# Root multiplied into the queries' x, one instruction per bank, products of ones in three places, and chunk 0 loaded later

## Chip, cores, metric

The kernel runs on the 8 NeuronCores of one Trainium2 chip, as one program with different data on each core. The metric is the device time in microseconds (us) of the slowest core.

## What is computed

One step of a two-layer decoder trunk: a prompt of 1024 tokens and 8 single new tokens (samples), all with 2048 features, in float32.

```python
# layer A: recurrent (RG-LRU)
xn = rmsnorm(x, g_pre); u, gate = split(xn @ w_in)            # 2048 -> 2 x 2048
conv = causal convolution of u over 4 taps
r = sigmoid(blockdiag(conv, w_r) + b_r); i = sigmoid(blockdiag(conv, w_i) + b_i)
a = exp(-8 * r * softplus(-lam)); h[t] = a[t] * h[t-1] + sqrt(1 - a[t]**2) * (i * conv)[t]
x = x + rmsnorm((h * silu(gate)) @ w_out, g_post)
# shared keys and values, once
k, v = split(rmsnorm(x, g_kv) @ w_kv)                          # 8 heads of 64 each
# layer B: sliding-window attention, window 128, 32 query heads of 64
xn = rmsnorm(x, g_pre); q, gate = split(xn @ w_qg)             # 2048 -> 2 x 2048
s = q . k / 8 + bias(distance); p = softmax over s and a sink per head; o = p . v
x = x + rmsnorm((o * silu(gate)) @ w_out, g_post)
```

Outputs are the new x, the recurrent layer's last states, and keys and values of the last window. `rmsnorm` multiplies by 1 / sqrt(mean of squares + 1e-6), per token; this factor is the "root" below.

## The kernel before

Features lie on the 128 partitions, tokens along the free axis, in 16 tiles (`KT`) of 128 features. Each core owns 128 tokens of the prompt and one sample. The recurrence needs every earlier token, so each core runs layer A's front over its own copy of up to 1026 token columns (`NT`), and from layer A's end on over 258 columns (`W1`: the block before its own, its own, the sample) or 130 (`W2`: its own and the sample).

Each float32 product is made from a rounded high part and a remainder, on both sides. ACT (or, in places, POOL) writes the high part, DVE or POOL the remainder. PE (TensorE) takes three passes: high by high, high by remainder, remainder by high. Where high part and remainder of the tokens lie side by side (2 x 130 columns), two passes give two halves of one bank, which have to be added (`paired_chunk`).

The stages, in PE's order:

1. Layer A's front, 8 blocks. `first_products` follows the tiles of x as they come in. Weights come as quarters (`raw`, three buffers, 256 KB each) on SP's queue; `high_quarters` on ACT rounds them (semaphore `w_hi`), POOL or DVE makes the remainder (`w_split`), PE counts what it has used (`w_used`). `gates` multiplies the convolution's result by the block-diagonal weights. PE does a block's gates between the products of the next block; those of the last block stand alone, behind its last products.
2. Layer A's output: 16 chunks of weights of 1 MB. All chunks of the rest, 72 in number, go through a ring of 4 buffers (`wraw`, `wsp`; `load_chunk` on SP, `high` on ACT or POOL, `low` on DVE; counts `c_hi`, `c_lo`, `c_used`, `c_read`). The outputs of layer A's earlier blocks were stored in DRAM (`y_s`) and are loaded again (`yh`, `yl`), on SP, behind chunk 0. The buffers of chunk 0 overlap with x of the first stage. In the last block ACT rounds chunk 0 (`high(0)`) between its last quarter and the convolution's rounding (`conv_hi`); DVE makes its remainder in two halves (`first_low`) between the steps of `input_gates`.
3. Keys and values, 8 chunks. PE first sums the squares of stage 2's output by a product with a tile of ones (`token_sum`); ACT takes the square root and DVE the reciprocal, and DVE and ACT make the new x (`x1`) tile by tile. `opening` takes the first three chunks together, tile by tile, as these come (`x1_lo`). Behind the fifth chunk PE sums the squares of x1; `r1` is the root for keys, values and queries. `XQ_TILES` says behind which of the eight chunks ACT and DVE split which tiles of the queries' x (`xq`, counts `xq_hi`, `xq_lo`); it isn't multiplied by the root.
4. Queries and gates, 32 chunks of 130 columns, with the attention of one group of heads spread behind them. PE waits for all 16 tiles of `xq` ahead of the first. DVE empties each chunk's bank: `add_parts` copies one half, adds the other, and a third instruction multiplies by `r1` (for queries also by 1/8). The softmax adds the bias from DRAM to the scores.
5. The output, 16 chunks of 130 columns, then root, residual and stores.

The order on each engine is the program's own, written out by hand; engines meet on semaphores. A wait stops its engine's whole queue, SP's too.

## Time and profile before

| | us |
|---|---|
| time, median of 2 runs (lowest to highest) | 962.38 (962.19 to 962.58) |
| the profiled execution's own time | 962.18 |
| its span, slowest core (core 2) | 960.4 |
| spans of all cores | 952.4 to 960.4 |

The profile shows one execution. A span runs from a core's first instruction to its last; the time holds some 1.8 us more. In its rows PE is the matrix product, PEld the load of weights beside it, DVE the vector engine, ACT the scalar engine, POOL GpSimd, SP the queue that issues most transfers; L480 is line 480 of the kernel. The granted clock of PE is given as a share of full speed, so 1.00 is 2.4 GHz and 0.50 is 1.2 GHz. Products are pipelined, so the duration of a single one overlaps with the next; the pace is read from a run of them.

### The profile page before, as it was taken

To read this page: it belongs to the slowest core of one execution; us is meant where nothing else is said; L and a number is where in the kernel's file an instruction comes from. 1 tells how busy PE (TensorE), PEld (TensorE's weight loads), DVE (VectorE), ACT (ScalarE), POOL (GpSimd) and SP (SyncE) were. 2 spreads that over 40 slices of the span, in tenths; PEclk is the share of its full clock that TensorE was granted. 3 is DMA by queue.
4 is the path that set the end of the run, shared out by engine and by line. 5 is a ranking of instruction groups with operands and counts; after the bars stand their busy time and mean duration, and the time that the engine had idled before them with its cause. 6 is when DMAs were issued, how large, how long until landed. Compare 5 with 4: busy or idle time off the path is not lost.

```text
span 960.4 us, 16107 instructions; the slowest of 8 cores (952.4 to 960.4 us)
## 1 busy us (share of the span) xinstructions
PE 918.7 (96%) x6608; PEld 900.7 (94%) x6608; DVE 644.0 (67%) x961; ACT 514.0 (54%) x816; POOL 293.1 (31%) x191
## 2 busy tenths in 40 slices
PE   5999999999999999999999979999799999999995
PEld 5999999999999999999999968999799888998995
DVE  6978493672762942943845947635987898889694
ACT  6843736436337336345345175635674675757571
POOL 1025273352361542532634410000101373433000
PEclk9999999999999999999999979999899999999998
DMA  9823054345243343322422493899178986676571
GB/s 243 240 77 102 20 112 109 74 106 107 64 114 90 89 113 71 103 77 55 106 66 65 114 328 127 259 157 306 50 269 220 294 268 217 224 239 222 178 240 45
DMA packets 45738, 143.13 MB, mean 149 GB/s; under 512 B 4493, under 2 KB 13637, under 8 KB 36192
## 3 DMA queue, kind: packets, MB, share of 16 engines
q1 hardware_dynamic: 34128, 126.10, 44.8%
q0 software_dynamic: 2064, 6.99, 4.2%
q10 hardware_dynamic: 9472, 9.01, 3.5%
q8 instruction: 52, 0.85, 0.4%
q14 instruction: 22, 0.18, 0.1%
HBM read 136.67 MB, written 9.61 MB: 152 GB/s over the span
## 4 chain that ended last, share of the span: by engine, by line
PE 79%; DVE 12%; ACT 4%; DMA 3%; issue 2%; POOL 1%; ACTq 0%; DVEq 0%; SPq 0%
PE ps L480 39%; PE ps L537 13%; PE ps L544 11%; PE ps L469 9%; PE ps L500 5%; DVE wsp L1230 4%; ACT wsp L782 1%; DMA wraw<-in_w_b 1%; DVE cv L1114 1%; DVE pp L1377 1%; DMA xland<-in_x_t 1%; DMA raw<-in_w_a 1%; POOL qsp L384 1%; PE ps L650 1%; DVE h L1211 0%
## 5 line engine op out<-in xcount | busy, mean ns | idle before, releaser
L480 PE MATMUL ps<-xh,qsp 128*128 128x342 f32 (+1 forms) x1856 | 349.0, 310 | 3.0 <-POOL qsp L384 2.9
L480 PEld LDWEIGHTS ps<-xh,qsp 128*128 128x128 f32 x1856 | 299.0, 189 | 3.4 <-POOL qsp L384 3.4
L384 POOL TENSOR_TENSOR qsp<-raw,qsp 128x512 fp32r<-128x512 f32 x116 | 194.9, 1689 | 304.6 <-ACT qsp L721 303.4
L480 PE MATMUL ps<-xl,qsp 128*128 128x342 f32 (+1 forms) x928 | 214.8, 310 | 0.0
L1230 DVE TENSOR_TENSOR wsp<-wraw,wsp 128x2048 fp32r<-128x2048 f32 x71 | 163.1, 2300 | 49.2 <-ACT wsp L782 48.0
L782 ACT ACTIVATE wsp<-wraw 128x2048 fp32r<-128x2048 f32 x71 | 135.7, 1913 | 90.4 <-PE ps L544 37.2
L480 PEld LDWEIGHTS ps<-xl,qsp 128*128 128x128 f32 x928 | 161.6, 189 | 0.0
L721 ACT ACTIVATE qsp<-raw 128x512 fp32r<-128x512 f32 x128 | 78.1, 625 | 135.6 <-PE ps L480 93.8
L537 PE MATMUL ps<-yh,wsp 128*128 128x258 f32 x768 | 142.1, 286 | 6.7 <-DVE yl L1306 4.9
L544 PE MATMUL ps<-xq,wsp 128*128 128x260 f32 x1024 | 129.5, 285 | 0.0
L544 PEld LDWEIGHTS ps<-xq,wsp 128*128 128x128 f32 x1024 | 124.4, 188 | 4.6 <-issue 4.5
L537 PEld LDWEIGHTS ps<-yh,wsp 128*128 128x128 f32 x768 | 120.6, 191 | 8.0 <-DVE yl L1306 5.3
L537 PE MATMUL ps<-yl,wsp 128*128 128x258 f32 x384 | 109.3, 285 | 0.0
L1151 DVE SCALAR_TENSOR_TENSOR cv<-ps,cv 128x342 f32<-128x342 f32 x48 | 24.7, 514 | 123.8 <-ACT ps L770 123.8
L469 PE MATMUL ps<-csp,gw 128*128 128x342 f32 x576 | 101.4, 325 | 5.2 <-issue 2.4
L469 PEld LDWEIGHTS ps<-csp,gw 128*128 128x128 f32 x576 | 93.6, 192 | 7.8 <-issue 3.6
L1114 DVE SCALAR_TENSOR_TENSOR cv<-u,prm,cv 128x1024 f32<-128x1024 f32 x48 | 75.9, 1582 | 0.7
L537 PEld LDWEIGHTS ps<-yl,wsp 128*128 128x128 f32 x384 | 73.6, 192 | 0.0
L418 POOL TENSOR_SCALAR pp<-pp,mx 128x256 f32<-128x256 f32 x32 | 47.2, 1487 | 74.0 <-DVE mx L1391 73.9
L544 PEld LDWEIGHTS ps<-y,wsp 128*128 128x128 f32 x512 | 61.6, 188 | 2.1 <-issue 2.1
L544 PE MATMUL ps<-y,wsp 128*128 128x260 f32 x512 | 62.3, 283 | 1.2 <-DVE gb L1467 0.7
L1096 DVE TENSOR_TENSOR u<-ps,rstd 128x342 f32<-128x342 f32 x48 | 21.7, 508 | 48.0 <-PE ps L480 48.0
(203 smaller groups left out, 947.5 us busy)
## 6 DMA issues: line engine op xcount, KB each, us to landing
wraw<-in_w_b SPq DMA_DIRECT2D x72, 1024.0 KB, 7.6
raw<-in_w_a SPq DMA_DIRECT2D x128, 256.0 KB, 3.7
xland<-in_x_t SPq DMA_DIRECT2D x16, 513.0 KB, 13.0
raw<-in_w_ri SPq DMA_DIRECT2D x16, 256.0 KB, 3.5
bias_blk<-bias_row ACTq DMA_DIRECT2D x8, 512.0 KB
biasb<-bias_blk POOLq DMA_DIRECT2D x4, 1024.0 KB, 13.4
y_s<-csp ACTq DMA_DIRECT2D x14, 258.0 KB, 4.8
x<-in_x_t POOLq DMA_DIRECT2D x1, 2064.0 KB, 39.0
```

What stands on the lines that cost most here:

```text
L384: pool.tensor_tensor(lo, raw[:, n % RAWQ, :], hi.bitcast(F32), ALU.subtract).then_inc(S["w_split"], 1)
L418: op = pool.tensor_scalar(e, e, mx[:, 5 + n % 2, hf:hf + 1], None, ALU.mult)
L469: op = pe.matmul(ps[:, RB_ + gate, 0:TG], gw[:, wp, gate, k, m * P:(m + 1) * P], csp[:, g % 2, xp, k, :], start=(k == 0 and n == 0), stop= ...
L480: op = pe.matmul(ps[:, bank + g, 0:c.stop - c.start], qsp[:, RANK[x] % NQ, wp, k % QK, :], x_part(xp, k, c), start=(k == 0 and n == 0), st ...
L500: op = pe.matmul(ps[:, 3 * tile + g, 0:TG], qsp[:, RANK[0, tile, j] % NQ, wp, k % QK, :], x_part(xp, k, grp(g)), start=(k == 0 and n == 0) ...
L537: op = pe.matmul(ps[:, chunk_bank(c), 0:W1], wsp[c % RING][:, wp, k, :], (yh, yl)[xp][:, k, :], start=(k == 0 and n == 0), stop=(k == KT - ...
L544: op = pe.matmul(ps[:, chunk_bank(c), 0:2 * W2], wsp[c % RING][:, wp, k, :], both[:, k].rearrange("p a n -> p (a n)"), start=(k == 0 and w ...
L721: act.activation(quarter_parts(n)[0], raw[:, n % RAWQ, :], ACT.Copy).then_inc(S["w_hi"], 1)
L782: act.activation(wsp[c % RING][:, 0], wraw[c % RING][:], ACT.Copy).then_inc(S["c_hi"], 1)
L1114: op = dve.scalar_tensor_tensor(out=v[:, 0:SEQ], in0=u[:, tap:tap + SEQ], scalar=col(R_CW + tap), in1=v[:, 0:SEQ], op0=ALU.mult, op1=ALU.add)
L1151: dve.scalar_tensor_tensor(out=cv[:, m, grp(g)], in0=ps[:, IB, 0:TG], scalar=1.0, in1=cv[:, m, grp(g)], op0=ALU.add, op1=ALU.mult)\
L1230: dve.tensor_tensor(wsp[c % RING][:, 1], wraw[c % RING][:], wsp[c % RING][:, 0].bitcast(F32), ALU.subtract).then_inc(S["c_lo"], 1)
```

## The change

Seven edits:

- SP issues chunk 0 when all quarters of stage 1 are rounded (`w_hi` at 144), in place of when PE has used the last wide tile (`w_used`). POOL, in place of ACT, rounds it, behind its last remainder of stage 1.
- `keep_clock` is new: products of the tile of ones with itself, 128 columns, into a bank that nobody reads at that time. 14 stand ahead of `first_products`, 8 ahead of the last block's gates, 19 behind the sum of squares that precedes the keys and values.
- DVE multiplies the own columns of all 16 tiles of x1 by `r1`, in one instruction (`xn`), behind the fifth chunk of stage 3. `xq` is split from `xn`: ACT waits for it (`xn_ready`).
- `XQ_TILES` moves all 16 tiles behind the sixth and the seventh chunk, 7 and 9.
- `add_parts` is one reduction over the two halves of the bank, with `c_read` on it; the multiplication by `r1` behind it is gone, for queries and gates.
- The factor 1/8 moves into the softmax's instruction, which computes (score + bias) x 1/8 in place of x 1.
- So the bias is held times 8, multiplied where it was copied out of PSUM.

```diff
--- before.py
+++ after.py
@@ -60,7 +60,7 @@
 CHUNKS = C_O2 + KT
 PPR = 4
 OPEN = 3
-XQ_TILES = [range(0), range(0), range(0), range(0, 4), range(4, 10), range(10, KT), range(0), range(0)]
+XQ_TILES = [range(0), range(0), range(0), range(0), range(0), range(0, 7), range(7, KT), range(0)]
 X1_GROUPS = [slice(0, 1), slice(1, 2), *[slice(n, n + 2) for n in range(2, KT, 2)]]
 SCALE_KV = [range(0), range(0), range(0), range(0, 3), range(3, 5), range(5, 6), range(6, 7), range(7, 8)]
 LOADS_AT_X = {0: 2, 2: 1, 4: 1, 6: 1, 9: 1, 11: 1, 13: 1, 15: 1}
@@ -194,6 +194,9 @@
     vT = sb("vT", [P, KVT, W1], where=z)
     th = sb("th", [P, 2, W2], where=z)
     sbias = sb("sbias", [2 * NB, 4, OWN], where=z)
+    zl = ExitStack()
+    xn = sb("xn", [P, KT, W2], where=zl)
+    zl.close()
     pT = sb("pT", [P, 2, 2, 2, 2, OWN], where=z)
     z.close()
     sb("o_place", [P, KT, W1])
@@ -236,7 +239,7 @@
              "wraw0 wraw1 wraw2 wraw3 c_hi c_lo c_used c_read o_sq o_acc norm_mm acc_ready xres_in x1_ready x1_hi x1_sq x1_lo xq_hi xq_lo x1_sum "
              "kv_out v_turned v_read kv_scaled cache_in bias_in0 bias_in1 sbias_in bias_ready s_done s_read negm p_exp p_ready p_turned "
              "pt_read o_done o_read th_ready silu_done q_ready smp_q smp_pe smp_dve smp_act y2_ready y2_hi y2_lo y_final y_out "
-             "setup_done diag_act rsum_ready o_gain eps_ready").split()
+             "setup_done xn_ready diag_act rsum_ready o_gain eps_ready").split()
     S = {n: ctx.enter_context(nc.semaphore(n)) for n in names}
     X_IN = [ctx.enter_context(nc.semaphore(f"x_in{k}")) for k in range(KT)]
     RAW = [S[f"raw{n}"] for n in range(RAWQ)]
@@ -340,7 +343,7 @@
                 n += 1
         for n in range(n, BLOCKS * BQ):
             load_quarter(n)
-        sp.wait_ge(S["w_used"], used(BLOCKS - 1, 1))
+        sp.wait_ge(S["w_hi"], BLOCKS * BQ)
         load_chunk(0)
         for m in range(2):
             sp.wait_ge(S[f"y_out{m}"], 16 * (BLOCKS - 1))
@@ -382,6 +385,8 @@
             hi, lo = quarter_parts(n)
             pool.wait_ge(S["w_hi"], n + 1)
             pool.tensor_tensor(lo, raw[:, n % RAWQ, :], hi.bitcast(F32), ALU.subtract).then_inc(S["w_split"], 1)
+        pool.wait_ge(S["w_used"], used(BLOCKS - 1, 1))
+        high(0)
         pool.wait_ge(S["w_used"], BLOCKS * 4 * NQ)
         high(1)
         pool.wait_ge(S["y_ready"], 2 * BLOCKS)
@@ -435,6 +440,11 @@
 
     @block.tensor
     def _(pe):
+        def keep_clock(bank, count):
+
+            for _ in range(count):
+                pe.matmul(ps[:, bank, 0:P], ones[:], ones[:], start=True, stop=True)
+
         def token_squares():
 
             pe.wait_ge(S["ones_ready"], 1)
@@ -513,6 +523,8 @@
                 pe.wait_ge(S["x_lo"], k + 1)
                 pair(k, range(2, 3))
 
+        pe.wait_ge(S["ones_ready"], 1)
+        keep_clock(IB, 14)
         first_products()
         for segment in SEGMENTS[1:]:
             for x in segment:
@@ -574,6 +586,7 @@
             pe.wait_ge(S["o_sq"], count * KT)
             pe.matmul(ps[:, bank, 0:w], ones[:], sq[:, (KT - 1) % 4, 0:w], start=False, stop=True).then_inc(S["norm_mm"], 1)
 
+        keep_clock(1, 8)
         for s in range(6):
             gates(BLOCKS - 1, s // 2, s % 2)
 
@@ -595,6 +608,7 @@
         for c in range(OPEN, KT):
             whole(c, chunk)
         token_sum(1, W1, SCORE_BANK)
+        keep_clock(IB, 19)
 
 
         def x1_tile(k):
@@ -777,8 +791,6 @@
             act.wait_ge(WRAW[c % RING], 16 * (c // RING + 1))
             if c >= RING:
                 act.wait_ge(S["c_used"], c - RING + 1)
-            if c == 0:
-                act.wait_ge(S["w_used"], used(BLOCKS - 1, 1))
             act.activation(wsp[c % RING][:, 0], wraw[c % RING][:], ACT.Copy).then_inc(S["c_hi"], 1)
 
         def y_high(i, m):
@@ -837,7 +849,6 @@
                 high_quarters(r + 7)
                 store(i - 1, 1)
                 high_quarters(r + 12)
-                high(0)
                 conv_hi(i, 0)
                 conv_hi(i, 1)
                 gate_tanh(i, 0)
@@ -905,8 +916,10 @@
                 root_of(r1[:], ps[:, SCORE_BANK + 1, 0:W1], 2)
             if n == OPEN:
                 act.wait_ge(S["x1_sum"], 1)
+            if n == OPEN + 2:
+                act.wait_ge(S["xn_ready"], 1)
             for k in XQ_TILES[n]:
-                act.activation(xq[:, k, 0, :], x1[:, k, OWN:W1], ACT.Copy, scale=prm[:, k, R_BPRE:R_BPRE + 1]).then_inc(S["xq_hi"], 1)
+                act.activation(xq[:, k, 0, :], xn[:, k, :], ACT.Copy, scale=prm[:, k, R_BPRE:R_BPRE + 1]).then_inc(S["xq_hi"], 1)
         act.wait_ge(S["kv_scaled"], 2 * KVT)
         act.dma_start(t["o_k"], kT[:, :, OWN:W1]).then_inc(S["kv_out"], 16)
         act.dma_start(t["o_v"], vT[:, :, OWN:W1]).then_inc(S["kv_out"], 16)
@@ -1049,7 +1062,7 @@
                 dve.wait_ge(S["tab_in"], 32)
                 dve.memset(tab[NBUCKET:NBUCKET + 1, :], 1.0).then_inc(S["tab_ready"], 1)
         dve.wait_ge(S["bias_mm"], 1)
-        dve.tensor_copy(brow, ps[0:NH, RB_, 0:BW]).then_inc(S["bias_sb"], 1)
+        dve.tensor_scalar(brow, ps[0:NH, RB_, 0:BW], float(HD) ** 0.5, None, ALU.mult).then_inc(S["bias_sb"], 1)
         dve.wait_ge(S["mask_in"], 64)
         dve.wait_ge(S["const_in"], 16)
         own.step(dve.tensor_scalar(nsks[:], nsks[:], -1.0, None, ALU.mult))
@@ -1308,7 +1321,7 @@
 
         def xq_low(k):
             dve.wait_ge(S["xq_hi"], k + 1)
-            dve.scalar_tensor_tensor(out=xq[:, k, 1, :], in0=x1[:, k, OWN:W1], scalar=prm[:, k, R_BPRE:R_BPRE + 1], in1=xq[:, k, 0, :].bitcast(F32),
+            dve.scalar_tensor_tensor(out=xq[:, k, 1, :], in0=xn[:, k, :], scalar=prm[:, k, R_BPRE:R_BPRE + 1], in1=xq[:, k, 0, :].bitcast(F32),
                                      op0=ALU.mult, op1=ALU.subtract).then_inc(S["xq_lo"], 1)
 
         def times_r0(tiles):
@@ -1358,6 +1371,9 @@
                 low(C_KV + n + RING)
             if n == OPEN:
                 inverse_root(r1[:], 4)
+            if n == OPEN + 1:
+                dve.tensor_tensor(xn[:], x1[:, :, OWN:W1], r1[:, OWN:W1].unsqueeze(1).broadcast_to([P, KT, W2]), ALU.mult)\
+                    .then_inc(S["xn_ready"], 1)
             for m in SCALE_KV[n]:
                 scale_kv(m)
             for k in XQ_TILES[n]:
@@ -1374,7 +1390,7 @@
             if n >= PPR:
                 dve.wait_ge(S["p_turned"], n - PPR + 1)
             for e in range(2):
-                op = dve.tensor_tensor_reduce(pp[:, n % PPR, e, :], score_part(n, e), biasb[:, g % 2, e * 4 + n % 4, :], 1.0, NEG,
+                op = dve.tensor_tensor_reduce(pp[:, n % PPR, e, :], score_part(n, e), biasb[:, g % 2, e * 4 + n % 4, :], HD ** -0.5, NEG,
                                               ALU.add, ALU.max, mx[:, 0, e:e + 1])
             op.then_inc(S["s_read"], 1)
             dve.wait_ge(S["s_read"], n + 1)
@@ -1399,7 +1415,7 @@
         def sample_max(g):
             dve.wait_ge(S["smp_pe"], 3 * g + 1)
             dve.wait_ge(S["sbias_in"], 32)
-            own.link(dve.tensor_tensor_reduce(sp_[:], ps[0:2 * NB, SB, 0:OWN], sbias[:, g, :], 1.0, NEG, ALU.add, ALU.max, sx[:, 0:1]))
+            own.link(dve.tensor_tensor_reduce(sp_[:], ps[0:2 * NB, SB, 0:OWN], sbias[:, g, :], HD ** -0.5, NEG, ALU.add, ALU.max, sx[:, 0:1]))
             own.link(dve.scalar_tensor_tensor(out=sx[:, 1:2], in0=sx[:, 0:1], scalar=-1.0, in1=nsks[:, g:g + 1], op0=ALU.mult, op1=ALU.min))
             dve.tensor_tensor(sx[:, 2:3], sx[:, 1:2], nsks[:, g:g + 1], ALU.subtract).then_inc(S["smp_dve"], 1)
 
@@ -1430,8 +1446,8 @@
         def add_parts(out, c):
 
             psum = ps[:, chunk_bank(c), 0:2 * W2]
-            own.link(dve.tensor_copy(out, psum[:, W2:2 * W2]))
-            own.link(dve.tensor_tensor(out, psum[:, 0:W2], out, ALU.add))
+            dve.tensor_reduce(out, psum.rearrange("p (a n) -> p n a", a=2), mybir.AxisListType.X, ALU.add).then_inc(S["c_read"], 1)
+            dve.wait_ge(S["c_read"], c + 1)
 
         gate, silus = 0, 0
 
@@ -1458,14 +1474,10 @@
                     dve.wait_ge(S["s_done"], 4 * (g - 1))
                 s = q[:, g % 2, p % 4, :]
                 add_parts(s, c)
-                dve.scalar_tensor_tensor(out=s, in0=s, scalar=HD ** -0.5, in1=r1[:, OWN:W1], op0=ALU.mult, op1=ALU.mult).then_inc(S["c_read"], 1)
-                dve.wait_ge(S["c_read"], c + 1)
                 dve.sem_inc(S["q_ready"], 1)
             else:
                 s = gb[:, g % 2, p % 4, :]
                 add_parts(s, c)
-                dve.tensor_tensor(s, s, r1[:, OWN:W1], ALU.mult).then_inc(S["c_read"], 1)
-                dve.wait_ge(S["c_read"], c + 1)
                 dve.sem_inc(S["gs_ready"], 1)
                 gate += 1
             for g, b in enumerate(Q_DONE):
@@ -1488,7 +1500,6 @@
             c = C_O2 + n
             dve.wait_ge(S["c_used"], c + 1)
             add_parts(o[:, n, 0:W2], c)
-            dve.sem_inc(S["c_read"], 1)
             if n:
                 add_squares(n - 1, KT, KT - 1, W2)
             if n == KT - 1:
```

## Rows read from the trace of the kernel before

**Rows 1.** the page: head; engines' busy us, share, instructions.

```profile
span 960.4 us, 16107 instructions; the slowest of 8 cores (952.4 to 960.4 us)
...
PE 918.7 (96%) x6608; PEld 900.7 (94%) x6608; DVE 644.0 (67%) x961; ACT 514.0 (54%) x816; POOL 293.1 (31%) x191
```

**Rows 2.** PE's waits: who, releaser: us in total, times, longest.

```profile
PE ps L480 <- POOL qsp L384: 2.9, 1, 2.9
...
PE ps L658 <- DVE ob L1416: 2.1, 2, 1.6
```

**Rows 3.** PE at the keys' first tile: start, us, instruction, idle, releaser.

```profile
678.43 0.58 PE L537 MATMUL ps<-yh,wsp 128*128 128x258 f32 x1 [4.91 <-DVE yl L1306]
```

**Rows 4.** stretches: engines' busy us, PE's granted clock, DMA share, GB/s.

```profile
554.00:557.00 3.00, 2.75 (x12) 2.65 (x12) 0.00 (x0) 1.06 (x1) 0.20 (x1) 0.50 1.03 326
670.00:680.00 10.00, 4.96 (x30) 4.15 (x30) 7.04 (x13) 5.13 (x10) 0.00 (x0) 0.81 0.50 191
680.00:700.00 20.00, 20.00 (x157) 20.00 (x157) 17.14 (x28) 12.92 (x32) 2.65 (x4) 0.92 0.28 68
```

**Rows 5.** the chain that ended last, from 545: start, us, what.

```profile
545.35 6.86 DMA raw<-in_w_a
...
552.94 1.27 POOL qsp L384
...
554.25 2.95 PE ps L480 x12
...
597.12 75.16 PE ps L537 x624
```

**Rows 6.** landing of the last two raw quarters, then of chunk 0.

```profile
DMA to landing us min/median/max: 3.3/5.1/6.9
...
DMA to landing us min/median/max: 10.2/10.2/10.2
```

**Rows 7.** timelines of DVE, ACT, POOL and PE around the last gates.

```profile
545.26 5.94 DVE L1114 SCALAR_TENSOR_TENSOR cv<-u,prm,cv 128x1024 f32<-128x1024 f32 x3
...
555.94 1.91 ACT L782 ACTIVATE wsp<-wraw 128x2048 fp32r<-128x2048 f32 x1 [3.08 <-DMA wraw<-in_w_b]
...
570.15 1.90 POOL L378 TENSOR_SCALAR wsp<-wraw 128x2048 fp32r<-128x2048 f32 x1 [15.95 <-DMA wraw<-in_w_b]
...
573.68 3.57 PE L469 MATMUL ps<-csp,gw 128*128 128x342 f32 x18 [0.79 <-DVE cv L1151]
```

**Rows 8.** timeline of PE on core 5, the last gates' products.

```profile
554.57 6.86 PE L469 MATMUL ps<-csp,gw 128*128 128x342 f32 x36 [1.85 <-issue]
...
567.98 2.16 PE L469 MATMUL ps<-csp,gw 128*128 128x342 f32 x12 [0.30 <-ACT h L768]
```

**Rows 9.** timeline of PE, products with the tile of ones.

```profile
63.67 2.25 PE L453 MATMUL ps<-h,ones 128*128 128x128 f32 x18
```

**Rows 10.** DVE's remainders of the keys' tiles alone, one stretch.

```profile
679.40:692.50 13.10, 6.69 (x15) 0.86 0.00 1
```

**Rows 11.** timeline of PE, its first products.

```profile
11.04 3.48 PE L500 MATMUL ps<-xh,qsp 128*128 128x342 f32 x12 [11.04 <-DVE qsp L1013]
```

**Rows 12.** timeline of DVE ahead of the queries' stage.

```profile
710.77 1.76 DVE L1290 RECIPROCAL r<-r 128x258 f32<-128x258 f32 x1
...
721.64 1.68 DVE L1311 SCALAR_TENSOR_TENSOR xq<-x,prm,xq 128x130 fp32r<-128x130 f32 x6
723.76 2.29 DVE L1230 TENSOR_TENSOR wsp<-wraw,wsp 128x2048 fp32r<-128x2048 f32 x1 [0.44 <-ACT wsp L782]
```

**Rows 13.** queries' stage as a stretch; DVE's groups (busy us, mean ns).

```profile
727.10:884.50 157.40, 153.63 (x1244) 142.86 (x1244) 132.51 (x303) 102.78 (x190) 65.94 (x40) 1.00 0.77 241
...
L1461 DVE SCALAR_TENSOR_TENSOR q<-q,r 128x130 f32<-128x130 f32 x16 | 5.5, 346 | 0.5
L1434 DVE TENSOR_TENSOR q<-ps,q 128x130 f32<-128x130 f32 x16 | 4.7, 294 | 0.6
L1433 DVE COPY q<-ps 128x130 f32<-128x130 f32 x16 | 4.6, 285 | 0.0
```

## Prediction

> **What bounds the kernel now.** I read the page's first part, then the waits of TensorE (PE), then the chain that ended last around each of PE's long waits, then the timelines of the other engines there. The page shows PE busy for 918.7 of 960.4 us [rows 1]. So nothing off PE counts, unless PE waits for it, and there are three ways to gain: fill or shorten PE's 41.7 idle us, run it at 2.4 GHz where it was granted 1.2, or give it less to do. The change gives it no less of the model's own products. Two waits of PE bear on the change directly: 2.1 us in two pieces for DVE in the queries' stage [rows 2], and 4.9 us in one piece, up to 678.43, for the first tile of x ahead of the keys and values [rows 3]. The granted clock tells where more is lost: 0.50, the lower level, in 554 to 557, and 0.81 and 0.92 in the stretches from 670 to 700 [rows 4]. Each of these follows idle time of PE.
>
> The chain around 545 to 560 shows why PE was idle there [rows 5]. The last quarter of the first weights is issued at 545.35 and takes 6.86 us to land; POOL splits it at 552.94 for 1.27 us; PE starts it only at 554.25 and, at the lower clock, takes 2.95 us for 12 products. Behind it lies chunk 0 of the next weights, issued 0.4 us later on the same queue: it lands 10.2 us after its issue [rows 6], while the two raw quarters at that place took 3.3 and 6.9 us. Then ACT: it rounds chunk 0 from 555.94 to 557.85, and only after that the convolution's result, which DVE had finished at 551.20 [rows 7]. So the last gates wait for a chunk that nobody needs yet. On core 2, the slowest, the gates' products end at 577.25 [rows 7]. Core 5 never fell to the lower clock there; its gates ran from 554.57 to 570.14, 15.6 us [rows 8].
>
> **The change part by part.** The sum is for core 2, against the profiled execution's own 962.2 us: 960.4 of span and 1.8 around it. The median of the runs shown, 962.4, is the same thing.
>
> *Chunk 0 later, rounded on POOL.* SP now holds chunk 0 back until the last quarter is rounded. That quarter then travels alone: 545.35 + 3.3 = 548.7; rounding and hand-over to POOL 0.7 (552.21 to 552.94), split 1.27: ready at 550.7. PE wanted it at 551.3 (554.25 less the 2.9 us it waited [rows 2]). So PE doesn't stop, stays at 2.4 GHz and ends these 12 products at 12 x 0.120 = 1.4 us, near 552.9. The price of 0.120 for one product 258 wide is 75.16 us / 624 [rows 5]. The convolution's rounding on ACT now starts at 551.2 rather than 557.85, so the gates' operands are there by about 553. Eight products of ones stand in PE's queue between. Nine such products (18 passes, as each is done in two) took 2.25 us [rows 9], 0.25 each, so 2.0 us: gates start at 554.9. With core 5's 15.6 us they end at 570.5, not 577.25: **6.7 us gained**. What is moved also has a queue behind it. On SP the reload of the earlier outputs (both halves) and chunks 1 to 3 are queued behind chunk 0's new wait: all start 3.7 us later. The gates' 15 us cover that; if the transfers were the limit already, 3.7 us of the gain would go. On POOL nothing waits behind the rounding, which costs 1.90 us for such a chunk [rows 7]. On DVE the halves of chunk 0's remainder stand between the steps of the gates: a late chunk 0 stops the gates there. Issued at 549.4, it lands at 559.6 if it takes as long as before (10.2) and at 553.1 if it takes the 3.7 us by which it followed the raw quarter (555.94 less 552.21); I take the middle, 556.4, rounded at 558.3. DVE wants it near 558, so it costs nothing; at the late end it costs about 3 us. Bounds: 3 to 7.5 us gained.
>
> *Nineteen products of ones ahead of the keys and values.* 19 x 0.25 = 4.75 us in a gap of 4.9, so PE is free just as the tile comes. The clock then stays up. After the wait PE lost half of 680 - 678.43 and 0.08 x 20 us, 2.4 us of full-speed work [rows 4]. The tiles behind it come at 15 in 13.1 us, 0.87 us each [rows 10], and PE takes 9 x 0.120 = 1.08 us for one, so they only hold it at the first two or three, about 1 us in all. **1.2 us gained**; bounds 0 (each product 5% longer than the gap allows, or the clock falls anyway) to 2.4.
>
> *Fourteen products of ones at the start.* They take 3.5 us at 2.4 GHz or at most 7 at 1.2, and start when the ones are written, within the first 1 us; PE's first real product starts at 11.04, and its 12 took 3.48 us [rows 11] where 12 gate products of the same width took 2.16 on core 5 [rows 8]. That is 1.3 us to be had. But at least 3 us are idle again ahead of 11.04, and after 2.9 idle us at 551.3 the clock was down [rows 2, 4]. I take **0**; bounds 0 to 1.3.
>
> *Root multiplied into x.* All 16 tiles of the queries' x now wait for the root, and lie in the last two places of the keys' and values' stage: 7 and 9. Up to the seven, DVE's load stays level: nine remainders fewer at 0.28 (1.68 us for 6) [rows 12], 2.5, against one multiplication of 2080 columns, about 2.3 (the two-input remainder of 2048 takes 2.29). The nine are the trouble. In that place DVE takes the next chunk's remainder from 723.76, as soon as ACT has rounded it, to 726.05 [rows 12], scales one tile of 258 columns (some 0.3) and then makes nine remainders: 2.5 us, up to 728.9. PE ends the keys' and values' products at 727.1, the start of the queries' stage [rows 13], and its first product of that stage waits for all 16 tiles. Before, the last six were done at 723.3. ACT's new wait for the multiplied x stands behind its rounding of a chunk, and only x's own roundings queue behind it; DVE takes the nine later than ACT gives them. **1.8 us lost**; bounds 1 to 3.
>
> *Banks emptied by one instruction.* A queries' chunk cost DVE 0.285 for a copy, 0.294 for an addition and 0.346 for the multiplication by the root [rows 13], 0.93 in three instructions, each waiting for the one before; a gate's chunk has the same pattern (16 and 16 chunks). Now one reduction reads 260 numbers from the bank. No row shows a reduction. Below, it can't be cheaper than the copy of 130, 0.285; above, the dearest rate in this trace is DVE's reciprocal, 1.76 us for 258 columns [rows 12]. The nearest row is an addition of two inputs over 2048 columns, 2.29 [rows 12], 1.1 ns a column: 0.29 for 260 and a fixed part, as the copy's 0.285 for 130 shows about 0.15. I take 0.45: 0.48 less per chunk, 15 us of DVE's 132.5 in that stage [rows 13]. PE sees only its waits there: 2.1 us for DVE [rows 2]. **1.5 us gained**, bounds 0 to 3. The 16 last chunks have two instructions turned into one; PE sees that where it enters the output's products and at the very end, twice about 0.3: **0.6 gained**.
>
> The Trainium skill speaks against this edit: VectorE: DVE Perf Modes, Rules for kernel authors, calls `tensor_reduce` the slowest DVE operation and advises restructuring, though its tier table gives it one element a cycle, as for any operand in PSUM. No row here shows a reduction, so the trace can't say. By that tier the estimate stays 0.45; by the warning the fourth rival below comes nearer.
>
> *Bias held times 8.* The factor takes the place of a constant in instructions that exist anyway; a copy at the start becomes a multiplication of the same size. Nothing either way; no wait is added.
>
> Sum: 6.7 + 1.2 - 1.8 + 1.5 + 0.6 = 8.2, so 962.2 - 8.2 = **954.0 us**. The metric is the slowest core, and the others lie up to 8 us below [rows 1]; core 5 has little to gain at the gates, but core 2's forecast still ends above its old 952.4, so I add nothing.
>
> **The rivals.** (1) *Chunk 0 is late, or the queue behind it is the limit.* For it: 10.2 us to land before, and the reloads still right behind it on the queue. Against: the raw quarter no longer lies ahead. It keeps 3 of the 6.7 us: 957.7. (2) *The clock is held at the start as well and DVE's relief takes all of PE's waits there.* For: PE does run for some us at the start; against: the idle time after it. 954.0 - 1.3 - 1.5 = about 951. (3) *The products of ones don't do what they are for*, and the clock falls in all places, while they stand in PE's way: nothing at the keys, and 1.5 us lost at the gates, and the multiplied x costs 3: 958. (4) *Slower: the reduction makes DVE the bound of the queries' stage.* DVE is idle 157.4 - 132.5 = 24.9 us there, and loses some 29 us of old instructions (32 x 0.9): 54 us for 32 reductions. From 1.68 us each DVE decides, and each 0.1 us more costs 3.2. A reciprocal's rate, 1.8, gives about 958; from 2.1 on the kernel is slower than before, and at 2.4 us the time is 954 + 32 x 0.72 + 1.5 = about 979. For: the two numbers of a sum lie far apart in the bank; against: the additions and copies of this trace run at 1.1 ns a column. The Trainium skill's warning above speaks for it too.
>
> **How the numbers follow.** Chances: forecast 0.57; (1) 0.17; (2) 0.13; (3) 0.08; (4) 0.05. The bounds of the terms carry the forecast itself from about 950 to 957. To leave out no more than 2 in 10 the range takes in (1) to (3) with a spread of their own: 947 to 961. A measurement of this kernel can tell about 2% from no change; that is 943 and 982. The best end of all terms together is 954.0 - 0.8 - 1.2 - 1.3 - 0.8 - 1.5 = 948, so faster by over 2% has 0.03; rival (4) at its far end gives slower 0.02; the rest, 0.95, is within 2%.
>
> **What would show it.** Right: no wait of PE for POOL ahead of the last 12 products of the first stage; ACT's rounding of the convolution straight behind DVE's; gates ending near 570; a granted clock of 1.00 from 560 to 690; a new wait of PE of about 1.8 us for DVE's remainders at the head of the queries' stage; one reduction of about 0.45 us per chunk. Wrong: the gates stopped by DVE's wait for POOL's rounding of chunk 0; a reduction over 1 us; the lower clock at the first real products (expected), or none (rival 2).

## The result, and the profile after

The changed kernel takes 956.09 us (median of 9 runs, 954.78 to 957.95) against 962.84 of the kernel before on the same chip: ratio 0.9928, interval 0.9918 to 0.9939, so 0.7% less time. The forecast was 954.0 in a range of 947 to 961. The total is 2 us off, and that it is so close is in part luck: on core 2 the output stage was off by 3.9 us and the queries' stage by 2.4 the other way; they are taken apart below. In the experiments some executions, and in the last four all, had cores at a lower granted clock: times of experiments 1 to 8 are medians of the executions without it, and in 9 to 12 I compare ratios within the batch and stages on cores 0 and 1 up to 880 us, which were not disturbed there.

The page of the profiled execution (956.7 us; its slowest core is core 4):

```profile
span 954.8 us, 16179 instructions; the slowest of 8 cores (946.9 to 954.8 us)
...
PE 927.9 (97%) x6690; PEld 910.2 (95%) x6690; DVE 630.4 (66%) x882; ACT 512.2 (54%) x815; POOL 295.2 (31%) x192
```

PE is busy for 9.2 us more than in [rows 1], though the span is 5.6 us shorter: the products of ones are counted. DVE has 79 instructions less (both pages show the slowest core, core 2 before and core 4 here). The forecast was made for core 2, so I stay with it: 960.4 before, 954.4 after.

The last gates on core 2: first the stretch from their first product to their last (the columns of [rows 4]), then the waits of PE from 550 to 600.

```profile
555.70:571.25 15.55, 13.32 (x77) 11.44 (x76) 9.61 (x17) 13.30 (x25) 1.91 (x1) 1.00 0.98 302
```

```profile
PE ps L549 <- DVE wsp L1243: 5.1, 3, 2.5
PE ps L479 <- DVE cv L1164: 1.3, 3, 0.8
PE ps L479 <- ACT h L782: 0.9, 2, 0.6
PE ps L549 <- DVE yl L1230: 0.6, 1, 0.6
```

The wait for POOL of [rows 2] is gone, the clock is 1.00 where [rows 4] had 0.50, and the gates take core 5's 15.6 us [rows 8]. They end at 571.25, not 577.25 [rows 7]. But the first line is new in its size: PE now waits 5.1 us for the remainders of chunks 1 and 2 in the output stage, where the same line of the kernel before had 1.2 us in three pieces. This is what stands ahead of those waits, POOL and DVE and ACT in time order, as start, duration, instruction, idle time and releaser:

```profile
557.20 1.91 POOL L381 TENSOR_SCALAR wsp<-wraw 128x2048 fp32r<-128x2048 f32 x1 [4.82 <-issue]
573.73 2.48 POOL L381 TENSOR_SCALAR wsp<-wraw 128x2048 fp32r<-128x2048 f32 x1 [14.62 <-DMA wraw<-in_w_b]
```

```profile
576.24 2.29 DVE L1243 TENSOR_TENSOR wsp<-wraw,wsp 128x2048 fp32r<-128x2048 f32 x1 [1.81 <-POOL wsp L381]
...
581.56 2.56 DVE L1216 SCALAR_TENSOR_TENSOR cv<-cv,h 128x1368 f32<-128x1368 f32 x2 [2.87 <-ACT h L870]
584.04 2.29 DVE L1243 TENSOR_TENSOR wsp<-wraw,wsp 128x2048 fp32r<-128x2048 f32 x1
```

```profile
576.96 1.91 ACT L794 ACTIVATE wsp<-wraw 128x2048 fp32r<-128x2048 f32 x1 [3.85 <-DMA wraw<-in_w_b]
578.88 1.28 ACT L870 ACT_TABLE_LOAD   x1
580.18 2.02 ACT L870 ACTIVATE h<-h 128x1368 f32<-128x1368 f32 x2
```

```profile
578.59 0.39 PE L549 MATMUL ps<-yh,wsp 128*128 128x258 f32 x1 [2.31 <-DVE wsp L1243]
...
586.38 0.39 PE L549 MATMUL ps<-yh,wsp 128*128 128x258 f32 x1 [2.47 <-DVE wsp L1243]
```

Read it from the waits back. Chunk 1's remainder (DVE, 576.24) comes straight behind POOL's rounding (573.73), and POOL had been idle for 14.62 us until the chunk landed; the same rounding started at 570.15 before [rows 7]. So chunk 1 comes 3.6 us later while the stage that needs it begins 6 us earlier. Chunk 2's remainder (584.04) stands on DVE behind L1216, which waited 2.87 us for ACT's square roots, and these stood on ACT behind the rounding of chunk 2, for whose transfer ACT had sat idle for 3.85 us. One queue of transfers, two waits of PE.

The transfers were late, not their issue. SP issued chunks 1 to 3 from 554.56 on, 3.0 us earlier than before; its rows for the chunks behind chunk 0, first the kernel before, then this one:

```profile
557.60 39.82 SPq L332 DMA_DIRECT2D wraw<-in_w_b  x7
```

```profile
554.56 40.84 SPq L335 DMA_DIRECT2D wraw<-in_w_b  x7
```

What stands ahead of chunk 1 on that queue starts with chunk 0, issued at 550.60 where it had been 545.72. From there to POOL's rounding of chunk 1 it is 23.1 us now and was 24.4 before.

Core 2 kept the clock at 1.00 throughout. Core 4, the slowest, did not: behind its own wait of 1.7 us for chunk 1's remainder it reads

```profile
580.00:588.00 8.00, 7.41 (x49) 7.41 (x50) 6.29 (x8) 4.72 (x4) 0.00 (x0) 0.79 0.50 186
```

and core 1 has 0.79 from 584 to 588 and 0.93 from 588 to 600. Their output stages are 2.1 and 3.5 us longer than before, and their waits from 550 to 600 for remainders and for the last tiles 1.0 and 2.5 us; the 1 us left on each is, by this estimate, the clock's.

The keys' first tile: the products of ones, then the first product behind them (to set beside [rows 3]); below it two of the stretches of [rows 4].

```profile
671.34 4.40 PE L446 MATMUL ps<-ones 128*128 128x128 f32 x38
676.41 0.39 PE L549 MATMUL ps<-yh,wsp 128*128 128x258 f32 x1 [0.67 <-DVE yl L1319]
```

```profile
670.00:680.00 10.00, 8.66 (x65) 7.60 (x65) 7.86 (x15) 7.07 (x16) 0.00 (x0) 1.00 0.27 98
680.00:700.00 20.00, 20.00 (x169) 20.00 (x168) 18.08 (x25) 13.95 (x29) 2.66 (x4) 1.00 0.24 80
```

The queries' stage: PE's waits from 716 to 885, the stretch (to [rows 13]), and the reduction for the queries (busy us, mean ns).

```profile
PE ps L556 <- DVE xq L1324: 1.6, 1, 1.6
PE ps L654 <- POOL pp L423: 0.2, 1, 0.2
```

```profile
725.86:879.33 153.47, 153.24 (x1242) 142.82 (x1244) 120.29 (x242) 101.81 (x189) 65.04 (x39) 1.00 0.80 248
```

```profile
L1449 DVE TENSOR_REDUCE q<-ps 128x130 f32<-128x260 f32 x16 | 6.8, 423 | 3.9 <-PE ps L556 3.9
```

One wait of 1.6 us is new, at the head, and all the others but 0.2 us are gone. They had been more than the 2.1 us of [rows 2], 3.7 us with these two:

```profile
PE ps L640 <- ACT pT L934: 1.3, 3, 0.9
PE ps L631 <- DVE mx L1377: 0.3, 1, 0.3
```

Core 2 is a good case. Over the eight cores the queries' stage is 0.2 to 6.2 us shorter, 3.2 in the mean, and 1.3 on core 4. Cores 0, 3 and 6 of the changed kernel still wait for ACT's turned probabilities (1.4, 1.9 and 0.6 us); core 3:

```profile
PE ps L654 <- ACT pT L947: 1.9, 1, 1.9
```

At the start, the products of ones and the first real ones (to [rows 11]):

```profile
0.99 5.11 PE L446 MATMUL ps<-ones 128*128 128x128 f32 x28 [0.99 <-POOL ones L365]
10.86 3.27 PE L510 MATMUL ps<-xh,qsp 128*128 128x342 f32 x12 [4.76 <-DVE qsp L1026]
```

By stage, on core 2 (first to last product of each, or the wait between two):

| | before | after | difference | forecast |
|---|---|---|---|---|
| end of the gates | 577.25 | 571.25 | -6.0 | -6.7 |
| output stage | 95.2 | 99.1 | +3.9 | 0 |
| its end to the end of keys and values | 55.0 | 54.1 | -0.9 | -1.2 |
| wait ahead of the queries | none | 1.57 | +1.6 | +1.8 |
| queries' stage | 157.4 | 153.5 | -3.9 | -1.5 |
| rest | 75.9 | 75.1 | -0.8 | -0.6 |

### The profile page after: what moved, and what is told of

The parts are those of the page before. It is cut to its first block, busy times and chain, and to the rows that moved or that the text cites. A ratio compares the mean times of both kernels' runs of the same rounds, so it can differ in the third digit from the quotient of the medians.

```text
span 954.8 us, 16179 instructions; the slowest of 8 cores (946.9 to 954.8 us)
## 1 busy us (share of the span) xinstructions
PE 927.9 (97%) x6690; PEld 910.2 (95%) x6690; DVE 630.4 (66%) x882; ACT 512.2 (54%) x815; POOL 295.2 (31%) x192
## 4 chain that ended last, share of the span: by engine, by line
PE 81%; DVE 8%; DMA 5%; ACT 3%; POOL 1%; issue 1%; POOLq 0%; SPq 0%; DVEq 0%; ACTq 0%
PE ps L490 39%; PE ps L556 14%; PE ps L549 12%; PE ps L479 8%; PE ps L510 5%; DMA wraw<-in_w_b 4%; DVE wsp L1243 3%; DMA raw<-in_w_a 1%; ACT wsp L794 1%; DVE cv L1127 1%; POOL pp L423 1%; PE ps L664 1%; POOL qsp L387 0%; DVE h L1224 0%; PE ps L654 0%
## 5 line engine op out<-in xcount | busy, mean ns | idle before, releaser
L1127 DVE SCALAR_TENSOR_TENSOR cv<-u,prm,cv 128x1024 f32<-128x1024 f32 x48 | 75.9, 1582 | 0.7
L423 POOL TENSOR_SCALAR pp<-pp,mx 128x256 f32<-128x256 f32 x32 | 49.5, 1558 | 68.5 <-DVE mx L1407 68.5
L1109 DVE TENSOR_TENSOR u<-ps,rstd 128x342 f32<-128x342 f32 x48 | 21.7, 509 | 48.0 <-PE ps L490 47.9
```

Source lines behind the costliest of these rows:

```text
L423: op = pool.tensor_scalar(e, e, mx[:, 5 + n % 2, hf:hf + 1], None, ALU.mult)
L1127: op = dve.scalar_tensor_tensor(out=v[:, 0:SEQ], in0=u[:, tap:tap + SEQ], scalar=col(R_CW + tap), in1=v[:, 0:SEQ], op0=ALU.mult, op1=ALU.add)
```

## The experiments

**1. Chunk 0 early again.** The load's wait and the place of its rounding as before the change:

```diff
-        sp.wait_ge(S["w_hi"], BLOCKS * BQ)
+        sp.wait_ge(S["w_used"], used(BLOCKS - 1, 1))
         load_chunk(0)
...
-        pool.wait_ge(S["w_used"], used(BLOCKS - 1, 1))
-        high(0)
...
                 high_quarters(r + 12)
+                high(0)
                 conv_hi(i, 0)
```

> The changed kernel with chunk 0 early again: its load is issued as before the change, while the last raw quarter is still on its way, and ScalarE rounds it ahead of the last block; all ones products and everything behind them stay. Theory (the gain at the gates was partly handed to the transfers): the last quarter takes about 6.9 us to land again instead of 3.2 to 4.2 and TensorE waits some 3 us more ahead of the gates, while yh, yl and chunks 1 to 3 land about 2 us earlier and most of the 2 to 4 us of waits for the remainders of chunks 1 and 2 go. The 8 ones still stand ahead of the gates, which then take 15.6 us at the full clock or up to 17.6 at the lower one. Sum: 0 to 2 us above the changed kernel's 956.1, so 956 to 958. Rival (the forecast's own sum, in which the move of chunk 0 is worth all of 6.7 us): 961 to 963. Second rival (moving chunk 0 was worth nothing, only the ones were): 956.1, with the gates' start as in the changed kernel.

956.5 us, ratio 0.9925 (0.9911 to 0.9940): the same as the changed kernel. PE's waits on core 2 from 550 to 600:

```profile
PE ps L477 <- issue: 2.1, 1, 2.1
PE ps L488 <- POOL qsp L387: 1.9, 2, 1.6
PE ps L547 <- DVE wsp L1244: 1.2, 3, 0.4
```

The wait for the last quarter is back (1.9 for POOL, and behind it 2.1 for the gates' operands), the waits for remainders are back at 1.2. The output stage takes 95.2 us on every core, and ends at 670.0 on core 2, where the changed kernel's ends at 670.2. With the ones in place, moving chunk 0 is worth nothing in the sum. The time would fit the second rival too, but not its start of the gates, 559.40 where the changed kernel has 555.70. The gates ran at the full clock here:

```profile
559.40:574.97 15.57, 13.45 (x74) 11.43 (x75) 9.87 (x17) 13.57 (x25) 1.91 (x1) 1.00 0.98 344
```

**2. No ones ahead of the gates** (`keep_clock(1, 8)` left out).

> The changed kernel without the 8 products of ones ahead of the last block's gates (1.5 us on TensorE). Theory (the transfers of chunks 1 to 3 set the output stage): the gates and the output stage begin up to 1.5 us earlier, the waits for the remainders of chunks 1 and 2 grow by as much, and the time stays within 0.5 us of 956.1. Rival one (the ones lie on the path): 954.6. Rival two (the ones hold the clock): TensorE idles about 1 us there, the gates drop to the lower granted clock for part of their 15.6 us, take 16.5 to 17.6, and the time is 956 to 958.

956.09 us, ratio 0.9925 (0.9906 to 0.9943). On core 0, PE's waits and the gates:

```profile
PE ps L549 <- DVE wsp L1242: 3.6, 3, 2.2
PE ps L479 <- issue: 1.2, 1, 1.2
```

```profile
554.58:570.12 15.54, 13.43 (x73) 11.34 (x74) 9.90 (x17) 13.57 (x25) 1.90 (x1) 1.00 0.99 305
```

PE is idle for 1.2 us in place of 1.5 us of ones, and the granted clock stays at 1.00; the gates take 15.55 us or less on seven of eight cores, and 16.9 on core 1, at 1.00 too, where PE waits 2.5 us for ACT in them. The output stage ends at 669.2 on the slowest cores. As the theory had it: no difference.

**3. No ones ahead of the keys** (`keep_clock(IB, 19)` left out).

> The changed kernel without the 19 products of ones ahead of the keys. Theory: TensorE idles 4.9 us there again, the granted clock of the following 7 us falls as it did before the change, the keys' and values' stage takes 48.8 us instead of 47.9: 956.9 to 957.3, 0.8 to 1.2 us above the changed kernel. Rival (the stage is set by VectorE's remainders, the clock costs nothing in the sum): 956.1.

957.4 us, ratio 0.9928 (0.9913 to 0.9944): no difference that the times can tell. The keys' and values' stage can tell: core 2, from its first product to its last, and the same for the changed kernel:

```profile
674.57:722.96 48.39, 48.38 (x386) 48.12 (x386) 45.27 (x61) 31.33 (x61) 2.66 (x4) 0.96 0.47 164
```

```profile
676.41:724.29 47.88, 47.33 (x386) 46.66 (x386) 45.27 (x61) 31.30 (x61) 2.66 (x4) 1.00 0.48 166
```

It takes 48.1 to 49.1 us on the eight cores, 48.6 on average, against 47.9 on all eight with the ones. So 0.8 us, the lower end of the 0.8 to 1.2 expected.

**4. No ones at the start** (`keep_clock(IB, 14)` and its wait left out).

> The changed kernel without the 14 products of ones (28 passes, 5.3 us) at the start. Theory: the first products wait for data, the clock was at the lower level in them in the changed kernel's slowest core anyway, and what is slow there is slow within the time that the raw quarters need: no difference, 955.6 to 956.6. Rival (the ones bring the clock up for the first 12 products and that reaches the end): 957.4, 1.3 us above.

956.5 us, ratio 0.9929 (0.9911 to 0.9948): nothing, as expected. The first products on core 4:

```profile
11.18 3.76 PE L510 MATMUL ps<-xh,qsp 128*128 128x342 f32 x12 [11.18 <-DVE qsp L1024]
```

With the ones the same twelve took 3.27 (core 2) to 3.69 us (core 4): at most 0.5 us, and none of it is seen in the time.

**5. Two instructions for the reduction.**

```diff
-            dve.tensor_reduce(out, psum.rearrange("p (a n) -> p n a", a=2), mybir.AxisListType.X, ALU.add).then_inc(S["c_read"], 1)
+            own.link(dve.tensor_copy(out, psum[:, W2:2 * W2]))
+            dve.tensor_tensor(out, psum[:, 0:W2], out, ALU.add).then_inc(S["c_read"], 1)
```

> The changed kernel with the banks emptied by a copy and an addition again (before the change 0.285 and 0.294 us) in place of the one reduction (0.423 us); x is still multiplied by the root ahead of the product, so no multiplication follows. Theory (the waits of TensorE for VectorE in the queries' stage, 3.8 us before and 0.2 us after the change on core 2, went because VectorE does less per chunk, whichever instruction is saved): of the 0.50 us taken from a chunk 0.16 come back, a third, so about 1 us of those waits and perhaps 0.3 us in the last 16 chunks: 956.5 to 957.5. Rival one (the reduction is what freed the banks in time, all waits return): 959 to 960. Rival two (VectorE has room enough without it): 956.1 and no wait.

957.9 us (956.7 to 960.0), 0.4 over the range of the theory and under that of rival one. That reading is not firm: beside experiments 5 to 8 the kernel before took 961.3 us, 1.6 less than beside the changed kernel, so if each kernel is taken against the one before in its own batch the loss is 3.4 us and not 1.8, and lies in rival one's range. The stage tells more. Queries' stage on core 2, and its waits:

```profile
725.63:881.43 155.80, 153.37 (x1242) 142.80 (x1244) 124.12 (x273) 101.79 (x189) 71.21 (x39) 1.00 0.74 247
```

```profile
PE ps L654 <- POOL pp L423: 2.2, 2, 1.4
PE ps L556 <- DVE xq L1324: 1.6, 1, 1.6
```

DVE gets back 3.8 of the 12.2 us that the change had taken from it in that stage, but the stage gets back 2.3 of 3.9 us; it takes 155.8 to 156.0 us on all eight cores. They are waits for POOL's scaling of the probabilities, which itself waits for DVE's sums: between the theory, which had a third of the waits come back, and rival one, which had all.

**6. Root multiplied in behind the product again, reduction kept.** x is rounded and split unmultiplied, in the old places:

```diff
                 add_parts(s, c)
+                own.link(dve.tensor_tensor(s, s, r1[:, OWN:W1], ALU.mult))
                 dve.sem_inc(S["q_ready"], 1)
```

(the same for the gates' chunks).

> The changed kernel with the root multiplied in after the product again, 32 multiplications of 0.3 us on VectorE, and x rounded and split unmultiplied as early as before the change; the reduction stays. Theory (same as for the copy and addition): the wait of 1.57 us for the splits of x at the queries' start goes, the multiplication of x (2.3 us on VectorE, not on the path) goes too, and 0.29 of the 0.50 us per chunk come back, more than half, so about 2 us of TensorE's waits for VectorE in the queries' stage return: the sum is between -0.5 and +1, 955.5 to 957. Rival one (the reduction alone removed the waits): 954.5, TensorE without a wait at the queries' start or behind it. Rival two (the multiplication moved into x alone removed them): 958.

957.2 us (956.4 to 957.3), 0.2 over the theory's range and 0.8 under rival two. The wait at the head of the queries' stage is gone. Core 5, the stage and PE's waits:

```profile
723.07:878.15 155.08, 153.23 (x1244) 142.70 (x1244) 128.34 (x272) 103.04 (x190) 69.36 (x40) 1.00 0.75 243
```

```profile
PE ps L654 <- POOL pp L423: 1.4, 1, 1.4
PE ps L672 <- DVE ob L1427: 0.4, 1, 0.4
```

On this core that is 155.1 us without a wait ahead of them, against 153.5 and 1.6 ahead: the same. But core 5 is the best of cores 0 to 5. From the end of the keys' and values' products to the end of the queries', so with the wait at the head, in us:

| | mean | lowest to highest |
|---|---|---|
| before the change | 157.4 | 155.1 to 159.5 |
| changed kernel | 155.9 | 155.0 to 158.7 |
| experiment 5, two instructions | 157.4 | 157.3 to 157.5 |
| experiment 6, root behind the product (cores 0 to 5) | 157.7 | 154.9 to 160.0 |

So each edit alone leaves the mean where it was before the change, and both together take 1.5 us off it; that is a reading of one execution each, with cores further apart than that. Rival one falls, as waits are left on every core. Rival two falls by experiment 5, where x is multiplied by the root and 2.4 us of waits for POOL and DVE stand all the same. In both experiments these waits come to 2.4 us in the mean, though DVE has 4.2 us more to do on core 5 here than on core 2 there: they do not follow DVE's work in all. What makes cores 0, 2, 3 and 4 longer are waits of 1.3 to 3.0 us for ACT's turned probabilities; which edit brings those, or whether the transfers do, no run shows.

**7. Roots first on ScalarE.**

```diff
             if last:
-                act.wait_ge(S["c_hi"], 2)
-                high(2)
                 for n, cols in enumerate(PIECES):
                     act.wait_ge(S["w_ready"], i + n + 1)
                     act.activation(h[:, :, cols], h[:, :, cols], ACT.Sqrt).then_inc(S["root"], 1)
+                act.wait_ge(S["c_hi"], 2)
+                high(2)
```

> The changed kernel with one order changed on ScalarE: the rounding of chunk 2, which waits for that chunk's transfer, stands behind the square roots of the last block instead of ahead of them. Theory (the output stage's waits of 2 to 4 us have two causes one behind the other: chunk 1's remainder waits for chunk 1's transfer, chunk 2's remainder waits behind the last block's roots, which wait on ScalarE behind chunk 2's transfer): the second wait, 1.7 to 2.5 us on the slow cores, goes, the first stays; output stage 95.2 to 97 us instead of 97.3 to 99.1, time 953.6 to 954.6. Rival (the transfers alone set it): chunk 2's own wait stays or grows, 956.1.

952.5 us (951.7 to 955.5): 3.6 us less than the changed kernel by the two times, 2.1 if each is taken against the kernel before in its own batch. Expected were 1.5 to 2.5. PE's longest wait on core 2 from 550 to 600:

```profile
PE ps L549 <- DVE wsp L1243: 2.3, 1, 2.3
```

One of the two long waits is left, chunk 1's. The output stage takes 96.4 us on core 2 and 94.5 on cores that wait for no transfer: less than the 95.2 of the kernel before, as a wait of 0.6 us for the last tiles (L1230, behind the same roots) has gone with it. The expectation had not counted that part.

**8. Roots first, and chunk 1 ahead of the second half of yl.**

```diff
-        sp.dma_start(yl[:, 0:KT - 2, :].bitcast(F32), y_s[:, 1, 0:KT - 2, :]).then_inc(S["y_in1"], 16)
-        for c in range(1, CHUNKS):
+        sp.dma_start(yl[:, 0:YL, :].bitcast(F32), y_s[:, 1, 0:YL, :]).then_inc(S["y_in1"], 16)
+        load_chunk(1)
+        sp.dma_start(yl[:, YL:KT - 2, :].bitcast(F32), y_s[:, 1, YL:KT - 2, :]).then_inc(S["y_in2"], 16)
+        for c in range(2, CHUNKS):
             load_chunk(c)
...
+                if c == 0 and k == YL:
+                    pe.wait_ge(S["y_in2"], 16)
```

ACT's order is that of experiment 7.

> As the kernel with the roots first on ScalarE, and on SyncE's queue the second half of yl is loaded behind chunk 1 instead of ahead of it (TensorE waits for it at the eighth of 14 tiles of chunk 0). Theory: chunk 1 lands about 3.2 us earlier, its remainder is there in time, and with the roots first no wait is left in the output stage: 95.2 us on all cores, time 951.5 to 952.8, some 2 us below the kernel with the roots first alone. Rival one (the second half of yl comes too late in its turn): a wait inside chunk 0 of 1 to 3 us, time as with the roots first alone. Rival two (the slowest core is set elsewhere): no gain over 956.1.

951.1 us (950.6 to 952.2), ratio 0.9899 (0.9881 to 0.9916). On core 2:

```profile
PE ps L552 <- DVE wsp L1248: 1.0, 2, 0.7
```

The output stage takes 94.5 to 94.9 us on all cores. This is the lowest time of all, 5.0 us below the changed kernel by the two times and 3.4 if each is taken against the kernel before in its own batch.

**9. Both edits at the gates undone** (experiments 1 and 2 together).

> The changed kernel with both edits around the last block's gates undone: chunk 0 early again and no 8 products of ones. The theory by now: each of the two alone gives the same end of the output stage (about 670 us on the slow cores, 672 before the change), because either the ones keep the clock up over the wait for the last quarter, or there is no wait, and what the earlier gates bring beyond that is waited for in the output stage; so undoing both must cost what undoing one did not: gates of 16.5 to 17.7 us on the slow cores, output stage 95.2, its end near 672, time 957.6 to 958.6, 1.5 to 2.5 us above the changed kernel. Rival (neither edit matters for the end): 956.1. Second rival (the forecast's sum of the gates' edits, 6.7): 962.8.

Ratio 0.9969 (0.9956 to 0.9981), against 0.9949 (0.9930 to 0.9968) of experiment 10 in the same batch, whose output stage is as long as the changed kernel's: 2 us slower, with intervals that overlap. Core 0, the gates:

```profile
559.96:576.56 16.60, 14.39 (x74) 12.95 (x75) 9.86 (x17) 13.57 (x25) 2.08 (x1) 0.90 0.97 337
```

Clock 0.90, and the output stage ends at 671.6; core 0's ended at 671.6 before the change, and the slow cores' at 669.9 to 670.4 in experiment 1, at up to 669.2 in experiment 2 and at 670.1 to 671.0 in the changed kernel. Each edit alone does what both do. The size on these rows is 1 to 2 us. It rests on core 0: on core 1 the clock stayed at 1.00 and the gates took 15.55 us behind 3.4 us of idle time, as they had on that core before the change (15.6 behind 1.1 and 2.3).

**10. The queue's order alone** (the diff of experiment 8, ACT's order kept).

> The changed kernel with SyncE's queue alone changed: the second half of yl behind chunk 1; ScalarE's order stays, chunk 2's rounding ahead of the roots. Theory (two waits one behind the other, the later one behind ScalarE's order and chunk 2's transfer): the wait ahead of chunk 1 goes, the wait ahead of chunk 2 grows by the same 2 us, and the time stays at 955.5 to 956.3. Rival (the transfer of chunk 1 is the whole cause): output stage 95.2 to 97, 953.5 to 954.5.

The output stage keeps its 96.7 and 99.1 us on cores 0 and 1 (changed kernel: 96.7 and 98.7). Core 1, PE's waits from 550 to 600 (before the queue was changed, 4.3 us in two pieces of 2.1 and 2.2):

```profile
PE ps L552 <- DVE wsp L1248: 4.7, 2, 4.3
```

The wait ahead of chunk 1 went from 2.1 to 0.4, the one ahead of chunk 2 from 2.2 to 4.3. The two causes do stand one behind the other, and the later one has to go first.

**11. The last nine splits of x first**, on top of experiment 8: in the last but one of the keys' and values' steps ACT rounds and DVE splits the nine tiles ahead of that step's chunk of weights.

```diff
+            if n == OPEN + 3:
+                for k in XQ_TILES[n]:
+                    xq_low(k)
             if n:
                 low(C_KV + n + RING)
```

> Roots first on ScalarE and chunk 1 ahead of the second half of yl, and in the last but one of the keys' and values' steps the last nine tiles of the queries' x are rounded and split ahead of that step's chunk of weights. Theory (the 1.57 us wait at the queries' start is VectorE's and ScalarE's order, not their load): that wait goes, nothing else moves: 949.3 to 949.9 against 951.1 without the third edit. Rival (the weights' remainder that is pushed back comes late instead): a wait of 1 to 2 us for the third chunk of the queries' stage, 951.

Ratio 0.9911 (0.9893 to 0.9930). PE's waits from 716 to 885, core 1 (for experiment 8 this list held the 1.6 us for xq and 0.2):

```profile
PE ps L659 <- ACT pT L955: 1.1, 1, 1.1
PE ps L677 <- DVE ob L1444: 0.5, 1, 0.5
```

The wait at the head goes, and 1.6 us come back behind it on core 1, 0.9 on core 0. Neither side had that. The longer of the new waits is for ACT's turned probabilities, of which the changed kernel has 0.6 to 1.9 us on cores 0, 3 and 6; whether the new order or the transfers brought it, no run shows.

**12. As experiment 11 without the ones at the gates.**

> As the kernel with the three orders changed, without the 8 products of ones ahead of the gates. Theory (with the transfers no longer in the way of the output stage, the 1.2 us that TensorE runs ones ahead of the gates lie on the path, and the clock stays up over a wait of 1.2 us, as it did when the ones alone were left out): output stage begins 0.3 us earlier (1.5 us of ones against a wait of 1.2): 949.0 to 949.8, no measurable gain. Rival one (the clock falls on some cores): 950 to 951. Rival two (the whole 1.5 us comes back): 948.0.

Ratio 0.9924 (0.9902 to 0.9946) against 0.9911 in the same batch: no gain to be seen. On cores 0 and 1 the gates take 15.55 and 15.01 us behind 1.2 us of idle time.

## Why the prediction was right, and where it was not

*Gates, -6.7:* the mechanism was right and the number nearly so, -6.0. The last quarter, alone on its way, was issued at 546.68 and split by POOL at 550.65, 4.0 us later, where it had been 7.6; the gates began at 555.70 (forecast 554.9). Chunk 0 was no trouble: POOL rounded it from 557.20 to 559.11, the forecast had that end at 558.3, and the gates took their 15.6 us. The step that failed is the sentence behind it: "The gates' 15 us cover that". The text had all that is queued behind chunk 0 start 3.7 us later. Chunks 1 to 3 were issued 3.0 us earlier, as they wait for PE's last quarter, and still chunk 1 was rounded 3.6 us later: the queue behind chunk 0 was the limit already, and took back most of what the gates had won. The output stage is 3.9 us longer on core 2, as large as the 3.7 that the text named as the loss in that case. The second half of rival (1) came true, at a chance of 0.17; its time, 957.7, lies 1.6 above the measured one, and the queries' stage gave 2.4 more than the sum had. What I had not read is in the kernel before: POOL's rounding of chunk 1, 570.15 to 572.05, was released by its transfer after 15.95 idle us [rows 7], and DVE took the remainder at 580.35 in that trace:

```profile
580.35 2.28 DVE L1230 TENSOR_TENSOR wsp<-wraw,wsp 128x2048 fp32r<-128x2048 f32 x1
```

So there were 8.3 us of slack, and the forecast's own numbers spent 6.7 on earlier gates and 3.7 on a later queue, 10.4 together. Measured it was 6.0 and 3.6, and 0.6 for a longer rounding (2.48 for 1.90): 1.9 us over the slack, which is DVE's idle time of 1.81 ahead of that remainder. Experiment 1 shows the exchange (both gone, same end), 7, 8 and 10 which transfer and which order carry it. The sign "a granted clock of 1.00 from 560 to 690" held on core 2 and not on cores 1 and 4.

*Which of the two edits works:* the sum put all of the 6.7 on chunk 0. By experiments 1, 2 and 9 either edit alone brings the output stage's end to 669 to 671 from 671.6 to 672.3, and the second adds nothing.

*Ones at the keys, -1.2:* the mechanism was right and the size a little high. 38 passes took 4.40 us, the clock stayed at 1.00, and the stage is 0.9 us shorter on core 2; taking them out costs 0.8 on the average of the cores.

*Ones at the start, 0:* right. 4.76 us idle again behind them, and no difference without them.

*Root in x, +1.8:* right, 1.57, with the nine splits of 2.46 us behind the scaling as forecast. What the sum missed is that this edit and the next are not two terms to be added: by experiments 5 and 6 each alone leaves the mean of the cores where it was.

*One instruction for the banks, -1.5:* the duration was right (0.423 us against 0.45) and the term mis-sized: -3.9 in the queries' stage. The bound of 2.1 us was the row for DVE alone, and nearly all of that went, as did 0.3 for DVE's maximum. The other 1.3 were waits for ACT's turned probabilities, which the sum did not look at. The longest of them, up to 767.24, is not plainly DVE's: in the kernel before ACT makes that tile at 766.53, straight behind the rounding of a chunk of weights.

```profile
764.72 1.90 ACT L782 ACTIVATE wsp<-wraw 128x2048 fp32r<-128x2048 f32 x1
766.53 0.57 ACT L934 ACTIVATE pT<-ps 128x512 f32<-128x512 f32 x1
```

As such waits stay on three cores of the changed kernel, how much of the 1.3 us is the edit's stays open; the mean of the cores, -3.2, has the same doubt. Rival (4) fell with the 0.423: the Trainium skill's page VectorE: DVE Perf Modes has both the warning against reductions (Rules for kernel authors) and, in its tier table, one element a cycle for a reduction; to operands in PSUM the page gives that rate for fp32, as here, and not for any type. The runs side with the tier. Here one reduction of 260 numbers is cheaper than a copy and an addition of 130 each, 0.286 and 0.294 in experiment 5. (By its own sum that rival would have passed the time before from 1.9 us on, not from 2.1.)

*Last 16 chunks and the end, -0.6:* -0.8. The wait ahead of the final sum fell from 1.3 to 0.9, the two at the output's first products from 1.2 to 0.2; some 0.3 came back on core 2 behind the last product.

So 954.0 against 956.09 on the slowest core: of the 3.9 us that the output stage took back, 2.4 were made up by waits that went in the queries' stage without having been counted. That is luck, not a forecast; the slowest core, core 4, lost 2.1 in the one and gained 1.3 in the other.

## What to carry to other kernels

When a stage is made to start earlier, look up in the old trace what released its inputs: an idle engine that was "released by DMA" with some us to spare is the bound of the new one. Two waits in a row can share a queue, and taking away the first only lengthens the second, so end at the last of them. Products of ones and an earlier operand can be two cures for one fault; undo each and both before keeping both. And read a stage on all cores before one core's row is made the cause: here the queries' stage gained from 0.2 to 6.2 us by core.

## What the runs showed of the hardware

A reduction over two halves of a bank, 260 numbers from PSUM to 130 results, takes 0.42 us on VectorE, 0.16 less than the copy and addition that give the same. PE's clock stood at 1.00 in gates that came behind 1.2 us of idle time (experiment 2, core 0), behind 1.6 and 2.1 us in two pieces with the ones between (experiment 1, core 2) and behind 3.4 us in one piece (experiment 9, core 1), and at 0.90 behind 2.7 and 2.2 us (experiment 9, core 0). With the transfers held back for the last 256 KB quarter, that quarter took 4.0 us from issue to split instead of 7.6, and chunk 1, further back on the queue, was rounded 3.6 us later, though issued 3.0 us earlier.
